# Dense up-projection as seven half-size products in place of eight, and zero rows written in the attention stage

**Trace summary.** How to read it: one execution, slowest core, us unless ns; L and a number is a source line. 1 busy time by engine, 2 the same in 40 slices (tenths; PEclk the granted TensorE clock), 3 DMA queues, 4 the chain that set the end, 5 groups by cost and what they waited for, 6 DMA issues and landing times. The chain is left out here.

```text
span 4455.0 us, 84560 instructions
## 1 busy us (share of the span) xinstructions
PE 4190.2 (94%) x33615; PEld 4011.9 (90%) x33615; DVE 2129.1 (48%) x2867; ACT 1634.5 (37%) x2874; POOL 912.1 (20%) x655
## 2 busy tenths in 40 slices
PE   7999998998999999899887889999999999999993
PEld 6999997887989999899885678999999999999993
DVE  5666665765441111333336544444444544545554
ACT  5863332554210000222115424434344444444442
POOL 2444211433433323243211222000000000000001
PEclk9999999999999999999999999999999999999996
DMA  3223687565422222343200125556565666666675
GB/s 92 78 83 97 175 220 197 146 170 162 126 79 89 90 81 79 121 127 94 53 21 1 32 86 146 163 153 169 164 181 166 180 175 189 173 186 188 182 209 201
DMA packets 999025, 592.76 MB, mean 133 GB/s; under 512 B 114961, under 2 KB 957298, under 8 KB 998818
## 3 DMA queue, kind: packets, MB, share of 16 engines
q1 hardware_dynamic: 924112, 511.18, 41.3%
q10 hardware_dynamic: 65970, 52.44, 3.9%
q0 software_dynamic: 8736, 26.26, 1.8%
HBM read 493.67 MB, written 95.72 MB: 132 GB/s over the span
## 5 line engine op out<-in xcount | busy, mean ns | idle before, releaser
L2681 DVE TENSOR_TENSOR experts_w<-experts_raw,experts_w 128x1024 fp32r<-128x1024 f32 x352 | 415.4, 1221 | 143.5 <-ACT experts_w L2645 143.5
L210 PE MATMUL experts_pa<-experts_hx,experts_w 128*128 128x264 f32 (+6 forms) x1408 | 411.2, 292 | 2.9 <-DVE experts_w L2681 2.9
L210 PE MATMUL experts_pd<-experts_hid,experts_w 128*128 128x264 f32 (+6 forms) x1408 | 410.0, 291 | 0.0
L210 PE MATMUL experts_pb<-experts_hx,experts_w 128*128 128x264 f32 (+6 forms) x1408 | 408.7, 290 | 0.0
L212 PE MATMUL experts_pa<-experts_hx,experts_w 128*128 128x264 f32 (+6 forms) x1408 | 408.6, 290 | 0.0
L211 PE MATMUL experts_pd<-experts_hid,experts_w 128*128 128x264 f32 (+6 forms) x1408 | 408.5, 290 | 0.0
L211 PE MATMUL experts_pa<-experts_hx,experts_w 128*128 128x264 f32 (+6 forms) x1408 | 408.4, 290 | 0.0
L212 PE MATMUL experts_pd<-experts_hid,experts_w 128*128 128x264 f32 (+6 forms) x1408 | 408.1, 290 | 0.0
L212 PE MATMUL experts_pb<-experts_hx,experts_w 128*128 128x264 f32 (+6 forms) x1408 | 408.0, 290 | 0.0
L211 PE MATMUL experts_pb<-experts_hx,experts_w 128*128 128x264 f32 (+6 forms) x1408 | 407.6, 289 | 0.0
L210 PE MATMUL proj_pm<-hT,proj_w_hi 128*128 128x384 f32 (+1 forms) x1152 | 379.4, 329 | 0.5 <-POOL proj_w_lo L676 0.5
(11 more groups left out here) (444 smaller groups left out, 10688.2 us busy)
## 6 DMA issues: line engine op xcount, KB each, us to landing
experts_raw<-in_moe_w SPq DMA_DIRECT2D x352, 512.0 KB, 4.7
experts_raw<-in_moe_w SPq DMA_DIRECT2D x128, 704.0 KB, 6.0
projected<-proj_out SPq DMA_DIRECT2D x48, 544.0 KB, 4.0
proj_w<-in_gdn_w_in ACTq DMA_DIRECT2D x48, 512.0 KB, 4.1
ffnup_w<-in_ffn_w SPq DMA_DIRECT2D x44, 512.0 KB, 5.1
ffndown_w<-in_ffn_w SPq DMA_DIRECT2D x32, 704.0 KB, 4.7
mixout_w<-in_gdn_w_out SPq DMA_DIRECT2D x32, 512.0 KB, 4.1
hidden<-ffnup_hid ACTq DMA_DIRECT2D x22, 544.0 KB, 2.7
```

The costliest lines, as they stand in the source:

```text
L210: pe.matmul(out, as_r(w_hi), as_r(x_hi), start=first, stop=False)
L2681: dve.tensor_tensor(as_r(w[:, u, 1, x, 0:KD, :]), raw[:, x, u, 0:KD, :], w[:, u, 0, x, 0:KD, :], ALU.subtract).then_inc(split[x][u], 1)
```

**Starting point.**

| | us |
|---|---|
| median of three runs | 4458.29 |
| lowest and highest | 4457.72, 4463.59 |
| span of the profiled execution | 4455.0 |
| PE (TensorE matmul) busy | 4190.2 (94%) |
| PEld (weight load) busy | 4011.9 (90%) |
| DVE (VectorE) busy | 2129.1 (48%) |
| ACT (ScalarE) busy | 1634.5 (37%) |
| POOL (GpSimd) busy | 912.1 (20%) |

**Reference program.**

```python
D_MODEL = 1024
D_FF = 2816
...
def _dense_ffn(x, g, w1, w3, w2):
    h = _rmsnorm(x, g)
    return x + (jax.nn.silu(h @ w1) * (h @ w3)) @ w2
```

**Change tried.** The product of a unit (one of `w1`, `w3`, and two output tiles) is made by a scheme with seven half-size products and sums of operands and of results, in the place of eight half-size products. Each product has 4 of the 8 feature tiles, one tile of 128 output columns and 544 frames in two blocks of 272. The frames are multiplied by gain and inverse norm before they are split. Sums of frames are made once, sums of weights in each unit. The loops of this stage are written out, the frames' own buffer is gone, and the zero rows are written from the attention stage.

```diff
-def split_product(pe, out, w_hi, w_lo, x_hi, x_lo, first, last):
...
-    pe.matmul(out, as_r(w_hi), as_r(x_hi), start=first, stop=False)
-    pe.matmul(out, as_r(w_hi), as_r(x_lo), start=False, stop=False)
-    return pe.matmul(out, as_r(w_lo), as_r(x_hi), start=False, stop=last)
+def split_product(pe, out, w_hi, w_lo, x_hi, x_lo, first, last, resumed=False):
+    pe.matmul(out, as_r(w_hi), as_r(x_hi), start=first, stop=False, skip_group_check=resumed)
+    pe.matmul(out, as_r(w_hi), as_r(x_lo), start=False, stop=False, skip_group_check=resumed)
+    return pe.matmul(out, as_r(w_lo), as_r(x_hi), start=False, stop=last, skip_group_check=resumed)
...
+HALF = TOK // 2
+SET = HALF // 2
+KQ = KD // 2
+A11, A12, A21, A22, S1, S2, S3, S4 = range(8)
+B11, B21, T3, T1, T2, T4, B22 = range(7)
+FACTORS = {1: (A11, B11, 0), 2: (A12, B21, 0), 6: (S2, T2, 1), 7: (S3, T3, 2), 5: (S1, T1, 3), 4: (A22, T4, 2), 3: (S4, B22, 3)}
+USUAL, OPENING = (1, 6, 2, 7, 5, 4, 3), (1, 2, 7, 5, 6, 4, 3)
+SUMS = {S1: 1, S3: 2, S2: 3, S4: 4}
+RING = 3
+NPROD = len(FACTORS)
+def ffn_up_stage(nc, m, w1, w3, gain):
+    UNITS = KF
+    order = lambda n: USUAL if n else OPENING
+    place = lambda n, product: NPROD * n + order(n).index(product)
...
+        raw = st.sb("raw", [P, 2, KD, 2, P])
+        s1 = st.sb("s1", [P, KQ, P])
+        w = st.sb("w", [P, RING, 2, KQ, P])
+        x_hi, x_lo, plain = [], [], []
+        for c in range(NPROD):
+            x_hi.append(st.sb(f"x_hi{c}", [P, KQ, HALF]))
+            with nc.sbuf_tensor(f"ffnup_plain{c}", [P, KQ, HALF], F32) as own:
+                plain.append(own)
+            x_lo.append(st.sb(f"x_lo{c}", [P, KQ, HALF]))
+        act_a = st.sb("silu", [P, 2, TOK])
+        hid = [m["squares"], st.sb("hid", [P, TOK])]
+        pm = st.ps("pm", [P, 4, 2, 512])
...
+        quarter = lambda n, row, half: (act_a[:, row, half] if n % 2 == 0 else hid[row][:, half]).rearrange("p (b t) -> p b t", b=2)
+        bank = lambda role: pm[:, role, :, 0:SET]
...
+                def load(n):
+                    src = (w1, w3)[n % 2][:, (n // 2) * 2 * P:(n // 2 + 1) * 2 * P].rearrange("(k p) c -> p k c", p=P)
+                    for half in range(2):
+                        ks = slice(KQ * half, KQ * half + KQ)
+                        sp.dma_start(raw[:, n % 2, ks, :, :].rearrange("p k u c -> p k (u c)"), src[:, ks, :]).then_inc(raw_loaded[n % 2], 16)
+                load(0)
+                load(1)
+                for n in range(UNITS):
+                    if n + 2 < UNITS:
+                        sp.wait_ge(w_split, PRE + NPROD * (n + 1))
+                        load(n + 2)
+                    if n % 2:
+                        sp.wait_ge(gated, PRE + n // 2 + 1)
+                        for row in range(2):
+                            sp.dma_start(m["hid_dram"][n - 1 + row], hid[row][:, :]).then_inc(stored, 16)
...
+                def lower_w(g):
+                    n, at = divmod(g, NPROD)
+                    pool.wait_ge(w_rounded, PRE + g + 1)
+                    pool.tensor_tensor(as_r(w[:, g % RING, 1, :, :]), factor(n, FACTORS[order(n)[at]][0]), w[:, g % RING, 0, :, :], ALU.subtract).then_inc(w_split, 1)
+                def lower_x(which, raw_in, nth, k0=0, k1=KQ):
+                    pool.wait_ge(x_rounded, PRE + nth)
+                    pool.tensor_tensor(as_r(x_lo[which][:, k0:k1, :]), plain[raw_in][:, k0:k1, :], x_hi[which][:, k0:k1, :], ALU.subtract).then_inc(x_split_pool, 1)
+                for k in range(KQ):
+                    lower_x(B11, T1, k + 1, k, k + 1)
+                    if k == 1:
+                        lower_w(0)
+                for k in range(KQ):
+                    lower_x(B21, T4, KQ + k + 1, k, k + 1)
+                    if k == 1:
+                        lower_w(1)
+                lower_w(2)
+                lower_w(3)
+                lower_w(4)
+                pool.wait_ge(x_mixed, PRE + 3)
+                lower_x(B22, B22, 2 * KQ + 1)
+                for g in range(5, NPROD * UNITS):
+                    lower_w(g)
...
+                def product(n, which, ready=None):
+                    g, (_, of_x, role) = place(n, which), FACTORS[which]
+                    pe.wait_ge(w_split, PRE + g + 1)
+                    if which == 1 and n:
+                        pe.wait_ge(c11_taken if n % 2 else gated_first, PRE + (n + 1) // 2)
+                    if which == 2:
+                        pe.wait_ge(p1_copied, PRE + n + 1)
+                    if which == 6:
+                        pe.wait_ge(u2_ready, PRE + n)
+                    if which == 7:
+                        pe.wait_ge(c21_ready, PRE + n)
+                    if which == 5:
+                        pe.wait_ge(c12_ready, PRE + n)
+                    if which == 4:
+                        pe.wait_ge(u3_ready, PRE + n + 1)
+                    if which == 3:
+                        pe.wait_ge(c22_ready, PRE + n + 1)
+                    opens = which in (1, 6, 7, 5)
+                    for k in range(KQ):
+                        if ready:
+                            ready(k)
+                        for b in range(2):
+                            last = split_product(pe, pm[:, role, b, 0:SET], w[:, g % RING, 0, k, :], w[:, g % RING, 1, k, :],
+                                                 x_hi[of_x][:, k, b * SET:(b + 1) * SET], x_lo[of_x][:, k, b * SET:(b + 1) * SET], opens and k == 0, k == KQ - 1, resumed=True)
+                    last.then_inc(multiplied, 1)
+                for b, (c, n) in enumerate(BLK):
+                    last = pe.matmul(pm[:, b, 0, 0:n], m["const"][:, C_ONES * P:(C_ONES + 1) * P], m["squares"][:, c:c + n], start=True, stop=True)
+                last.then_inc(norms_summed, 1)
+                keep_busy(pe, m, pm[:, 3, 1, :], 10)
                 pe.wait_ge(rooted, PRE + 1)
...
+                split_by_pool = lambda at: lambda k: pe.wait_ge(x_split_pool, PRE + at + (k if at < 9 else 0))
+                split_by_dve = lambda at: lambda k: pe.wait_ge(x_split_dve, PRE + at)
+                for which, ready in ((1, split_by_pool(1)), (2, split_by_pool(5)), (7, split_by_dve(1)), (5, split_by_dve(2)), (6, split_by_dve(3)),
+                                     (4, split_by_dve(4)), (3, split_by_pool(9))):
+                    product(0, which, ready)
+                for n in range(1, UNITS):
+                    for which in USUAL:
+                        product(n, which)
...
+                def round_w(g):
+                    n, at = divmod(g, NPROD)
+                    which = FACTORS[order(n)[at]][0]
+                    if which in SUMS:
+                        act.wait_ge(w_summed, PRE + len(SUMS) * n + SUMS[which])
+                    else:
+                        act.wait_ge(raw_loaded[n % 2], PRE + 32 * (n // 2 + 1))
+                    if g >= RING:
+                        act.wait_ge(multiplied, PRE + g - RING + 1)
+                    act.activation(as_r(w[:, g % RING, 0, :, :]), factor(n, which), ACT.Copy).then_inc(w_rounded, 1)
+                def round_x(which, raw_in, ready, k0=0, k1=KQ):
+                    act.wait_ge(ready[0], PRE + ready[1])
+                    act.activation(as_r(x_hi[which][:, k0:k1, :]), plain[raw_in][:, k0:k1, :], ACT.Copy).then_inc(x_rounded, 1)
+                def copy_p1(n):
+                    act.wait_ge(multiplied, PRE + place(n, 1) + 1)
+                    if n >= 2:
+                        act.wait_ge(gated, PRE + n // 2)
+                    if n % 2:
+                        act.wait_ge(stored, PRE + 32 * (n // 2))
+                    act.activation(quarter(n, 1, first), bank(0), ACT.Copy).then_inc(p1_copied, 1)
+                def silu_first(n):
+                    act.wait_ge(multiplied, PRE + place(n, 2) + 1)
+                    act.activation(quarter(n, 0, first), bank(0), ACT.Silu).then_inc(c11_taken, 1)
+                def silu_rest(n):
+                    act.wait_ge(c12_ready, PRE + n + 1)
+                    rest = act_a[:, :, :].rearrange("p u t -> p (u t)")[:, HALF:2 * TOK]
+                    act.activation(rest, rest, ACT.Silu).then_inc(silued, 1)
+                act.wait_ge(norms_summed, PRE + 1)
+                for b, (c, n) in enumerate(BLK):
+                    last = act.activation(rooted_norms[:, c:c + n], pm[:, b, 0, 0:n], ACT.Sqrt, bias=m["eps"][:, :], scale=1.0 / D)
+                last.then_inc(rooted, 1)
+                for k in range(KQ):
+                    round_x(B11, T1, (x_scaled, k + 1), k, k + 1)
+                    if k == 0:
+                        round_w(0)
+                for k in range(KQ):
+                    round_x(B21, T4, (x_scaled, KQ + k + 1), k, k + 1)
+                    if k == 0:
+                        round_w(1)
+                round_w(2)
+                copy_p1(0)
+                round_w(3)
+                round_x(B22, B22, (x_scaled, 16))
+                round_x(T3, T3, (x_mixed, 2))
```

(187 more changed lines are left out.)

**After the run.** New time over old: 0.9944, so faster.

| | before | after |
|---|---|---|
| median of four runs, us | 4458.01 | 4432.90 |
| lowest and highest | 4454.97, 4463.59 | 4428.97, 4438.60 |
| span of the profiled execution | 4455.0 | 4431.6 |
| PE busy in the span | 4190.2 | 4140.9 |
| DVE busy | 2129.1 | 2275.8 |

The ratio of after to before is 0.9944, with a 95% interval of 0.9932 to 0.9956: the kernel is faster by 25.1 us. The forecast was 4421 us, in a range of 4405 to 4442.

What follows compares the result with a forecast made beforehand. TensorE was taken to bound the up-projection. Its end moves from 1836.9 to near 1793 us, minus 44; tail gives back 2 and short waits about 5, so minus 37 us: 4421 us, range 4405 to 4442.

Steps and rivals of the forecast that it cites:

- The change removes 62 us of matmuls: Up-projection on TensorE: 3168 matmuls at 166.1 ns (526.2 us) become 3696 at 125.6 ns (464.2 us), 62 us less.
- The new vector work is hidden in the steady part: Up-projection units: new sums and gates, about 8 to 10 us of vector work per 21.1 us unit, expected to be hidden.
- short waits of the finer products: Up-projection: brief TensorE waits at the smaller products, expected to give back about 5 us.
- The strongest rival: Up-projection: each of 154 products waits 0.3 us and the opening runs to 1360; kernel 4472 us; chance of slower 0.03.
- The tail gives back 2 us: End of the up-projection: storing two rows at once was expected to cost 2 us.
- The opening's VectorE work is about 32 us behind the reciprocal, and some 8 us more while GpSimd works beside it: Up-projection opening: scalings, differences, splits and sums, about 32 us plus an estimated 8, from 1304 to near 1345 us.
- its second term: Up-projection opening: the estimated 8 us more of VectorE time while GpSimd works beside it.
- The last products end 5 us behind VectorE: Up-projection opening: VectorE ends near 1345 us and the last products near 1350.
- The zero rows cost nothing: Zero rows moved to a stage whose DMA share is 0.00, expected to cost nothing.

**Why the forecast had the way right and the gain half as large again.**

The main cause of the measured 25.1 us (4458.01 to 4432.90) is that TensorE has an eighth fewer columns to multiply and never waits in the steady part: 3696 matmuls of 272 columns at 126.1 ns in the place of 3168 of 363 columns (the mean of blocks of 384 and 320) at 166.7 ns, 61.9 us less. 37.8 us of it are given back in the opening of the stage. It lasts some 80 us, and for 60 of them VectorE works without a gap and sets the pace, and not TensorE.

Point by point, each step of the forecast in a few words and then what the traces show:

**The change removes 62 us of matmuls.** It did: 61.9 us. The forecast's intervals, 125.6 and 166.1 ns, were both read from the count in a window and are 0.3 to 0.4% short of the 126.1 and 166.7 ns from start to start, so that their difference hardly suffers.

**The new vector work is hidden in the steady part.** It is. VectorE is busy 44 to 48 us in 100, and TensorE has no wait there. The 5 us set aside for short waits of the finer products were not needed. The strongest rival had two halves. The first, 0.3 us of wait at each of 154 products, did not come about: a product's results have 3 us, one product, and a bank sum takes 0.72. The second, an opening that runs to 1360 us in place of 1350, did, and went further: to 1365.7 us.

**The tail gives back 2 us.** It gives back nothing. From the last matmul to the first product of the next stage it is 17.40 us before and 17.37 after. There are two rows to store at the end, but less to compute: 1.4 us of VectorE's work in place of 2.7.

**The opening's VectorE work is about 32 us behind the reciprocal, and some 8 us more while GpSimd works beside it.** This is the step that failed, in its second term. The work starts at 1302.2 us (forecast 1304, less the 1.95 us by which the stage begins earlier) and ends at 1355.4: 53.2 us. Valued at what the same instructions take in this trace with GpSimd idle (0.71 us a scaling, 2.42 a difference of 2176 columns and 2.38 a split, 0.68 a sum of 512), it is about 33 us. The other 20.4 us are excess, and each instruction that shows it has one of GpSimd's beside it:

| instructions of VectorE | measured | with GpSimd idle | excess |
|---|---|---|---|
| eight scalings at 1302.18 | 11.02 | 5.72 | 5.3 |
| two sums of 512 at 1313 and 1315 | 3.47 | 1.36 | 2.1 |
| four scalings at 1316.63 | 7.08 | 2.86 | 4.2 |
| differences of 2176 at 1323.74 and 1339.87 | 6.88 | 4.84 | 2.0 |
| sum of 512 at 1343.30 | 5.32 | 0.68 | 4.6 |
| two splits of 2176 at 1348.54 | 6.89 | 4.75 | 2.1 |

So the term was 20.4 us and not 8: 12.4 of the missing gain. The trace before had the price already:

```profile
1297.99 8.58 DVE L1534 SCALAR_TENSOR_TENSOR h_ffn<-xT,gains,h_ffn 128x1088 fp32r<-128x1088 f32 x2 [2.28 <-ACT h_ffn L1507]
1308.40 4.61 POOL L219 TENSOR_TENSOR ffnup_w_lo<-ffnup_w,ffnup_w_hi 128x2048 fp32r<-128x2048 f32 x1
```

Two splits of 1088 columns took 8.58 us beside GpSimd, and four more took 5.03 us at 1313.36 us, when GpSimd had just ended. That is a factor of 3.4 for each. The forecast used only the second of them for the work and a guess for the rest.

Other neighbours do not explain the excess. Of the slow scalings, those that ran from 1304.27 to 1309.1 us did so while TensorE had no matmul. The sums of the steady part take 0.68 us with GpSimd idle while TensorE is busy all of the time. ScalarE was at work for 6.6 of the 10 us from 1327 to 1337, in which no VectorE instruction was slow. And hardly a DMA ran from 1310 to 1350 us (a share of 0.00). What goes with the excess is GpSimd, and who starts first: in the steady part a sum that starts 0.05 us behind a split takes 1.78 us, and one that starts just ahead of it takes 0.69, and then the split is the slow one (1.83 us instead of 1.29).

The Trainium skill's page "SBUF — State Buffer", in the section "Summary: rules for kernel authors", says that of a VectorE instruction with two inputs in SBUF and a GpSimd instruction which reads it, the second to issue blocks until the first has finished. The pair in the steady part agrees, and so does the 512-column sum that took 5.32 us and ended 0.55 us behind GpSimd's 7.01 us instruction.

**The last products end 5 us behind VectorE.** They end 10.3 us behind it, at about 1365.7 us, which is the other 5 us. The two last products take 6.1 us of these (48 x 126.1 ns). Two things stand ahead of them. After 6.65 us of idling, the fifth product runs at a granted clock of 0.50 (from 1352 to 1358 us): its matmuls follow each other at 0.227 us, so that its 24 take 5.4 to 5.8 us in place of 3.0. Half speed is 1.2 GHz, and the fast matmuls that follow are at 2.4. This product ended 2.5 us behind the last split, which had ended at 1355.43. And the sixth product does not wait for the last split alone: it adds to a bank whose sum must be taken first, and that sum uses the sum of the fifth product. The two ran from 1358.06 for 1.48 us, and the sixth product started at 1359.64, which is 1.7 us more. In the steady part these sums have a product's time to hide in; in the opening, with the products in another order, they have not. The forecast let the last products follow the split directly.

**The zero rows cost nothing.** Open by about a microsecond. The 11 blocks are issued from 2319.1 to 2336.0 us, land in a median of 12.4 us each instead of 5.3, and the attention's steps, from the first to the last, take 159.4 us instead of 158.6. The DMA queues are idle again from 2360 us on (a share of 0.00), far ahead of the stage's end. Whether the 0.8 us is theirs was not tried.

Sum of the misses: 12.4 us of slowdown, 5.3 behind the last split and 0.8 of work make the opening 18 us longer than forecast. The 21 steady units took 444.8 us, and the forecast had 443.1. So the stage is 24.1 us shorter and not 44. The 7 us set aside for waits and tail were not used, which makes good 7 of these 20 us: that is luck, as the waits have nothing to do with the opening. It leaves 13 us. Between 4421 and 4432.9 lie 12; the 2 us gained ahead of the stage and the 3 lost behind it are within what runs of one kernel differ by. Nearly all of the error is in a stretch that is 15% of the stage. What no run shows is what the excess is worth to the kernel: that it goes with GpSimd's instructions is read from where it stands and where it does not, and no kernel with GpSimd kept still in the opening was run. Nor would removing it shorten the kernel by all of 20.4 us: GpSimd's own work would have to go somewhere.

**What to carry to other kernels.**

A scheme that saves multiplications pays with sums and with operands that must be ready before the first product; price the steady part by interval times number, and the opening by the chain of the engine that makes the operands. In that chain, take a VectorE instruction's duration from a row in which GpSimd does what it will do in the new code: here it was 0.7 or 1.8 us for the same scaling. And check for each product of the opening what its bank waits for, not its operands alone.

**What the runs showed of the hardware.**

- A 512-column addition on VectorE took 0.68 us alone and 5.32 us beside a 7.01 us instruction of GpSimd. In the steady part it took 1.78 to 1.79 us (once 1.44) where it started 0.05 us behind a split of GpSimd, 1.59 where it started in the middle of one, and 0.68 to 0.69 with GpSimd idle or where it started first.
- The other side of it: the split of 512 columns on GpSimd took 1.28 to 1.29 us, and 1.82 to 1.83 where a sum of VectorE had started 0.01 to 0.02 us ahead of it.
- Not every VectorE instruction is slowed: the reciprocal of 1088 columns, with one tensor as input, took 6.94 us in the kernel before with GpSimd at work beside nearly all of it, and 6.95 in the kernel after with GpSimd idle.
- The fully written-out loops had no gap on TensorE in the 3528 matmuls behind the opening unit: the new stage's steady part is as dense as the looped one before (100.00 us busy in 100).
- Matmuls of 272 columns came every 126.1 ns and the mix of 384 and 320 every 166.7 ns: 0.464 and 0.460 ns a column, so that narrower blocks cost TensorE 1% here.
- After 14.01 us without a matmul, TensorE's next ones ran at half clock, and so they did after 6.65 us, though it had run at full clock just before that gap (matmuls every 0.126 us at 1344). A gap of 3.53 us was enough as well: full clock ahead of it (0.126 us at 1314), and a granted clock of 0.50 from 1318 to 1324 us behind it. Behind the gap of 1.69 us they came at full clock (1.00 from 1360 to 1366).
